# The split of x ahead of a weight's low part behind each LayerNorm

## What was changed

In `layer_norm` on VectorE, the loop that splits the four pairs of x comes first; the low parts of the second unit, and of the third where there is one (mixer), follow in order. No instruction is added or taken away, and the other engines' programs are the same.

```diff
-            for n, k in early[1:2]:
-                lo(n, k)
             for pair in range(4):
                 dve.wait_ge(x_scaled, turn * 4 + (pair + 1))
                 split_x(pair, turn + 1)
-            for n, k in early[2:]:
+            for n, k in early[1:]:
                 lo(n, k)
```

## What the kernel has to compute

```python
for l in range(DEPTH):                       # DEPTH = 2, x is 256 x 1024 float32
    x = layer_norm(ALPHA * x + 0.5 * swiglu(x, ffn1...), ln1...)   # (silu(x@Wg) * (x@Wu)) @ Wd, D_FF = 2816
    x = layer_norm(ALPHA * x + mixer(x, w_in, ...), ln2...)        # x @ w_in, then three branches
    x = layer_norm(ALPHA * x + 0.5 * swiglu(x, ffn2...), ln3...)
```

## Where the time went without the edit

| what | value |
|---|---|
| median of 3 runs | 1401.45 us (1401.25 to 1403.24) |
| profiled execution, its own time | 1403.12 us |
| its span in the profile | 1400.8 us |
| TensorE matmul busy | 1353.8 us, 97% |
| VectorE busy | 928.8 us, 66% |
| ScalarE busy | 663.4 us, 47% |
| chain that ended last | PE 95%, DVE 3%, ACT 2% |

### Profiler output for the unedited kernel

One profiled execution on the slowest core, in us unless ns is written; L12 is line 12 of the kernel. 1 busy time (PEld: TensorE's weight loads), 2 busy tenths in 40 slices (PEclk: granted clock), 3 DMA queues, 4 the chain that ended last, 5 costly groups with the idle time before them and its releaser, 6 DMA issues.

```text
span 1400.8 us, 20707 instructions
## 1 busy us (share of the span) xinstructions
PE 1353.8 (97%) x8440; PEld 1203.2 (86%) x8440; DVE 928.8 (66%) x978; ACT 663.4 (47%) x674; POOL 69.9 (5%) x59
## 2 busy tenths in 40 slices
PE   7999989999999999999999999899999999999997
PEld 6888879899899978888878888798998999788886
DVE  5665666788885656565665666676988656666565
ACT  5444455574354354444454444555744543544442
POOL 2980000000000000000000000000000000000000
PEclk9999999999999999999999999999999999999999
DMA  8655644544355545655545565436434555365562
GB/s 275 227 180 180 192 151 133 164 136 123 121 154 185 174 150 183 195 191 180 172 158 180 185 195 190 143 122 185 121 99 142 178 184 173 110 227 180 180 191 79
DMA packets 182312, 234.19 MB, mean 167 GB/s; under 512 B 5808, under 2 KB 161072, under 8 KB 182128
## 3 DMA queue, kind: packets, MB, share of 16 engines
q1 hardware_dynamic: 182016, 231.68, 52.1%
q0 software_dynamic: 240, 1.71, 0.4%
HBM read 232.33 MB, written 1.05 MB: 167 GB/s over the span
## 4 chain that ended last, share of the span: by engine, by line
PE 95%; DVE 3%; ACT 2%; issue 0%; DMA 0%; SPq 0%; DVEq 0%; ACTq 0%
PE ps L1283 24%; PE ps L1294 21%; PE ps L1223 11%; PE ps L1224 11%; PE ps L1225 11%; PE ps L1282 10%; PE ps L1286 1%; DVE wlo L748 1%; PE ps L1243 1%; PE ps L1392 1%; DVE z L864 1%; ACT whi L463 1%; PE ps L1410 0%; PE ps L1430 0%; PE ps L1440 0%; PE ps L1435 0%
## 5 line engine op out<-in xcount | busy, mean ns | idle before, releaser
L748 DVE TENSOR_TENSOR wlo<-raw,whi 128x2048 fp32r<-128x2048 f32 (+2 forms) x221 | 497.6, 2253 | 188.6 <-ACT whi L463 188.5
L463 ACT ACTIVATE whi<-raw 128x2048 fp32r<-128x2048 f32 (+2 forms) x221 | 415.3, 1881 | 354.2 <-PE ps L1225 206.2
L1283 PE MATMUL ps<-xpair,whi 128*128 128x512 f32 x1408 | 489.5, 397 | 5.0 <-DVE xpair L805 5.0
L1282 PE MATMUL ps<-xpair,wlo 128*128 128x256 f32 x1232 | 345.5, 280 | 0.0
L1283 PEld LDWEIGHTS ps<-xpair,whi 128*128 128x128 f32 x1408 | 255.2, 188 | 54.5 <-DVE xpair L805 5.7
L1223 PE MATMUL ps<-xpair,whi 128*128 128x256 f32 (+2 forms) x896 | 259.7, 290 | 10.7 <-DVE xpair L805 5.4
L1224 PE MATMUL ps<-xpair,whi 128*128 128x256 f32 (+2 forms) x896 | 255.9, 286 | 0.0
L1225 PE MATMUL ps<-xpair,wlo 128*128 128x256 f32 (+2 forms) x896 | 255.8, 286 | 0.0
L1282 PEld LDWEIGHTS ps<-xpair,wlo 128*128 128x128 f32 x1232 | 233.1, 189 | 8.1
L1223 PEld LDWEIGHTS ps<-xpair,whi 128*128 128x128 f32 (+2 forms) x896 | 170.4, 190 | 13.4 <-issue 12.4
L1224 PEld LDWEIGHTS ps<-xpair,whi 128*128 128x128 f32 (+2 forms) x896 | 170.3, 190 | 2.0 <-issue 1.0
(11 more groups left out here) (221 smaller groups left out, 1680.2 us busy)
## 6 DMA issues: line engine op xcount, KB each, us to landing
raw<-w_in SPq DMA_DIRECT2D x60, 1024.0 KB, 5.2
raw<-ffn_w_up SPq DMA_DIRECT2D x44, 1024.0 KB, 5.3
raw<-ffn_w_down SPq DMA_DIRECT2D x44, 1024.0 KB, 4.9
raw<-ffn_w_gate SPq DMA_DIRECT2D x43, 1024.0 KB, 5.4
raw<-w_br SPq DMA_DIRECT2D x12, 1024.0 KB, 5.0
raw<-w_out SPq DMA_DIRECT2D x8, 1024.0 KB, 4.9
raw<-mla_w_uq SPq DMA_DIRECT2D x4, 576.0 KB, 3.9
raw<-mla_w_ukv SPq DMA_DIRECT2D x2, 1024.0 KB, 5.6
```

What stands on the lines that cost most here:

```text
L463: act.activation(whi[:, k % RING, 0:n], raw[:, k % RING, 0:n], ACT.Copy).then_inc(w_hi, 1)
L748: dve.tensor_tensor(wlo[:, k % RING, 0:n], raw[:, k % RING, 0:n], whi[:, k % RING, 0:n].bitcast(F32), ALU.subtract).then_inc(w_lo, 1)
L1282: pe.matmul(ps[:, bank + c, 0:SEQ], wl[:, kk, cols], xhi[:, kk, :], start=False, stop=False)
L1283: last = pe.matmul(ps[:, bank + c, :], wh[:, kk, cols], xpair[:, kk, :, :], start=kk == 0, stop=kk == KC - 1)
```

## On the chip

About level: a run takes 0.41% less time than it did.

The changed kernel takes 1397.42 us (median of 7 executions, 1394.61 to 1399.73), the kernel before 1403.82 us in the same comparison. The two medians lie 6.4 us apart; the ratio, which goes with the means, is 0.9959, with a 95% interval of 0.9946 to 0.9973: faster by 0.41%, about 5.75 us. The median lies 2.2 us above the forecast and just inside that end; three of the seven executions lie above it.

What follows compares the result with a forecast made beforehand. The prediction took TensorE, busy 97% of the span, to bound the kernel except around norms, where it waits for x's split. Five norms times 1.15 us gave 1395.7 us; 0.5 us for the clock made 1395.2, range 1392.3 to 1398.0.

Steps and rivals of the forecast that it cites:

- that end: Upper end of the forecast's range for the changed kernel's time, 1398.0 us.
- The main cause: At each norm, the first split of x can start some 1.15 us sooner, shortening TensorE's stop.
- five times 1.15 us: Gain from the shorter stops at five norms: 5.8 us, giving 1395.7 us.
- the rest of the 2.2 us: At each norm, what remains of the 2.2 us after starting some 1.15 us sooner becomes a wait for ScalarE.
- the late low part costs nothing: Behind each norm, the delayed low part is done before TensorE needs it, and its freed buffer is wanted later still.
- about 2 us are left: Low part done near 517 in the second norm, first unit ending at 518.9; near 212 against 214.1 in the first.
- the clock term: Half-clock restarts after three of five norms partly spared: about 0.5 us per mixer norm, 1.6 in the third; 0.5 us added.
- a worse case: Half-clock restarts at second and fifth norm, 1.6 us each, plus low-part stalls of 1 us or more per norm: about 1404 us.

## Review

### Why the forecast had the gain right and its clock wrong

The main cause is the one that was forecast. Behind each norm TensorE stands until the first pair of x is split, and VectorE did a 2.2 us subtraction first that TensorE needed only a weight unit later. With the order swapped each stop is 1.2 us shorter: the waits for the split fell from 5.4 to 3.0 us in two norms and from 5.0 to 1.4 in three. With TensorE's stops filled by matmuls that nothing reads, so that it keeps its full clock, old and new order differ by 1.18, 1.19, 1.22, 1.17 and 1.22 us from norm to norm, 5.98 us in all. The forecast had five times 1.15 us.

That the rest of the 2.2 us turns into a wait for ScalarE was right: VectorE waits 0.92 us for the first pair of x in each norm.

That the late low part costs nothing was right, and that about 2 us are left: in the second norm it ends near 516.6 us, and the first unit ends at 518.5. Where the subtraction ran at both places, so that the stops were long again and the signalled low part later still, the kernel took 1404.11 us, ratio to the kernel before 1.0007 (0.9998 to 1.0017), and TensorE waited for no low part at a norm.

The step that failed is the clock term. The forecast added half a microsecond of gain for half-clock restarts spared at the five norms, and it put the half clock inside the mixers at nothing, without a reason. At the norms the term went well in the profiled run: the half-clock restarts of the first, third and fourth norm were gone, which gave 2.6 us beyond the shorter stops (the third stretch gained 2.77 us instead of 1.2, and each mixer came to its next long stop 1.72 us sooner). But in both mixers TensorE then fell to half clock behind a stop of 2.7 us for the copy of k_nope, where it had kept its full clock before; from that restart to the next long stop, of 2.6 us for the copy of rg, the mixers took 1.25 and 1.36 us more. Behind the stop for rg it fell in either kernel, but in the changed one it stayed at half clock longer, and from there to the next norm the mixers took 1.24 and 1.18 us more. That is 5.0 us lost in place of nothing, and the clock took 2.4 us of the profiled gain, where the forecast had it add 0.5. So the mixers took 305.98 and 306.05 us instead of 305.21 and 305.23, although their stop at the norm was 1.2 us shorter. With the two inner stops filled, the first mixer takes 302.02 us: all of the loss was half clock. Why the clock behaves otherwise there is open. The forecast had told of a slower clock only as a worse case, and there at the second and fifth norm, where no run here showed one.

Over all executions the loss is smaller. The means give 5.75 us of gain against the 5.98 us of the order alone, so the clock term comes to about -0.2 us, with an interval of 1.9 us to either side, which does not exclude the forecast's 0.5; the profiled execution is one with a low clock (0.990), and what those at 0.993 did inside the mixers no trace shows. The clock also moved the start of the sum: the forecast went out from 1401.45 us, the median of three executions, where the kernel before took 1403.82 over seven, and that difference of 2.4 us accounts for the 2.2 us by which the median lies above the forecast. That a gain so close to 6.25 us came out owes something to luck, as gains and losses by the clock nearly cancelled.

The Trainium skill, "TensorE: Matmul & The Clock Gate", section "What's actually happening", says that "the default state is throttled, and activity releases the throttle". The traces agree: 0.50 of the full clock behind a stop, that is 1.2 of 2.4 GHz, and 1.00 again once matmuls had run. The same section of the Trainium skill calls the cold stretch run-variable, and so it is here: over 21 executions with one code the granted clock of the kernel before went from 0.990 to 0.992, and its time from 1405.60 to 1401.51 us.

The new order at the mixer norms alone gave 0.4 us (ratio 0.9997, 0.9988 to 1.0006) and at the FFN norms alone 2.7 us (0.9981, 0.9971 to 0.9990), together less than the 5.75 us of both, by hardly more than the intervals allow. Their mean granted clocks, 0.9905 and 0.9904, lie below those of the kernel before beside them, 0.9917 and 0.9911; the changed kernel's is 0.9919. In the profiled run with the FFN norms alone the FFN stretches are as short as in the changed kernel, and 2.9 us are lost by half clock in a mixer whose code was not touched. So part of the shortfall is the clock; among executions of equal clock (0.991 and 0.992) the two gains still come to 4.5 us only. Why these two kernels have the lower clock on average, and whether the rest is more than noise, is open.

The 1.15 us by which the profiled run after is ahead at the first norm come before any instruction that was moved. They go with the pace of the very first matmuls: the first four small transposes of x took 1.11 us in the kernel before and 0.66 in the changed one, which reached the first norm's scaling at 202.78 and 201.63 us. The changed kernel with fills in the mixers alone took 1.12 us for them and got there at 202.60, so the new order does not bring this lead with it each time.

### What to carry to other kernels

Where one engine's queue feeds a waiting engine, order it by when each result is wanted: here 2.2 us of work that was wanted a weight unit later stood ahead of the work that was waited for, and the swap gave 1.2 us at each place, bounded by the next input, not by the work moved. Price a change of a few tenths of a per cent stage by stage in the trace, with the granted clock beside it, since half-clock stretches can move, also to stops far from the change, and take or give as much as the change is worth. To separate the two, fill the stops of old and new kernel alike and compare those.

### What the runs showed of the hardware

Behind stops of nearly the same length TensorE's clock fell in some and not in others. In the five profiled runs without fills (the kernel before, the changed one, the one with the subtraction at both places, and the two with the new order at one kind of norm) it fell behind the 2.6 us wait for rg in ten of ten. Behind the 2.7 us wait for k_nope it fell in two of six mixers entered by the old order and in four of four entered by the new one, these four in two executions. Behind a mixer norm it fell in six of six with the wait of 2.7 us, and with the wait of 1.5 us in two of six, the run filled inside the mixers alone included. It never fell behind the second and fifth norm, with the same 1.65 us wait as at the third, where it fell in each of the three profiled runs with the old order there.

Matmuls that compute nothing useful made the kernel faster: with the stops at the norms and the two inside each mixer filled, the old order took 1397.40 us, 0.9959 of the kernel before (0.9945 to 0.9972), and the new order 1390.70, 0.9916 (0.9903 to 0.9930).
